# A head's attention scores from one full and one half product, with the high and low parts of the keys stacked on 128 rows

## The chip, the cores and the metric

One core of one Trainium2 chip runs the whole program. The metric is the device time of one execution in microseconds. The kernel before took 1834.66 us, the median of three runs (1833.57 to 1834.83).

## The reference, cut to what matters

One encoder layer on 2048 tokens of width 1024. One input projection feeds three mixers: a gated MLP, windowed attention and a convolution. Their outputs go through one output projection, a layer norm, and then a mixture of 32 experts of which each token takes two. The change concerns the attention:

```
q = z[..., i1:i2]   # 8 heads of 64
k = z[..., i2:i3]   # 2 key heads of 64, each shared by 4 query heads
s = einsum('bnqkgd,bnskd->bnkgqs', qb, kb) * 64 ** -0.5   # a block of 128 queries against 3 blocks of 128 keys
s = where(|rel| <= 128, s + bias, -1e30)
p = softmax(concat([s, sink]))[..., :-1]
o = einsum('bnkgqs,bnskd->bnqkgd', p, vb)
```

All of it is float32. The kernel gets near float32 precision out of fp32r products by splitting an operand into a rounded high part and the remainder, its low part, and by adding three products: high by high, high by low, low by high.

## The kernel before, in words

Three parts run one after the other, each a block with an instruction list for each engine, written out by hand, with semaphores between the engines: `project_tokens`, `attend_tokens` and `run_experts`.

`project_tokens` holds channels on the partitions. Its work is 56 units (two halves of the sequence, each with 7 pairs of weight chunks, two groups of 512 tokens and two sides). TensorE makes 24 products of 512 columns for a unit (L491 to L493) into one of three PSUM banks in turn. A unit's kind says who takes it out of PSUM. A KEY unit holds both key heads, head 0 on partitions 0 to 63 and head 1 on 64 to 127: ScalarE writes the rounded high part, with the bias added, to `k_all[:, 0]` (L970), and VectorE the low part to `k_all[:, 1]` (L776). There are four KEY units, two in each half. A QUERY unit does the same into `q_stage` (L982, L781), and SP stores it to `q_kept` in DRAM (`store_q`, L391). Between its units VectorE works on the convolution, one step for each of 31 taps and two channel groups (L669), a fixed number of steps after each unit (`TAPS_AT`), on the low parts of the next weights (`w_lo`, through the helper at L603), and on scaling and splitting the output weights (L793, and L603 again), which GpSimd loads and stores. TensorE waits for `w_lo` ahead of a unit and for the convolution ahead of its mean (L558). SP issues the loads and stores in the order of the units.

`attend_tokens` takes 16 tiles of 128 queries. At step s, TensorE makes the scores of tile s, transposes the probabilities of tile s-1, makes the output projection of tile s-2 and serves the router for tile s-3. Inside a step it goes four times (`i` from 0 to 3, one query head of each of the two key heads) through `transpose_probs`, `scores` and `project`:

```
for i in range(QPAIRS):
    transpose_probs(attn, i)
    scores(z, i)
    project(out, i)
```

`scores` writes two PSUM banks, `S[0]` and `S[1]`, one for each key head. It makes three products for each head: high by high, high by low, low by high, each over 64 rows, the products of the two heads in turn (L1239). It waits for the tile's queries (`q_landed`) and for VectorE to have read the banks (`scores_read`). VectorE adds the bias and takes the maximum (`read_scores`, L1368), ScalarE makes the exponentials (L1634). SP loads the queries of a tile as one transfer of 512 KB into `q_tile` (`load_q`, L1160), for tiles 0 and 1 already from `project_tokens` (L448), for later tiles when the scores of the tile two before are made.

At the end of `attend_tokens` SP starts the loads of the first expert's weights, into space that `attend_tokens` used, once `wo_filled` and `scores_filled` say that it is free (L1202, L1206). `run_experts` is not touched by the change.

## Time and profile before

| | |
|---|---|
| median of three runs | 1834.66 us |
| the profiled execution's own time | 1834.38 us |
| its span | 1832.6 us |
| TensorE, matmuls (PE) | 1627.7 us, 89% |
| TensorE, weight loads (PEld) | 1277.8 us, 70% |
| VectorE (DVE) | 1338.2 us, 73% |
| ScalarE (ACT) | 930.8 us, 51% |
| GpSimd (POOL) | 307.7 us, 17% |

The span is the time between the first and the last record of the one execution that was profiled, and about 1.8 us lie around it. In rows of the trace, L1239 is line 1239 of the kernel; PE is a product on TensorE and PEld the load of its weights, which runs beside the products; `64*128` is the part of the array that a product uses, rows by columns; SPq is SP's queue of transfers. Starts are in us from the beginning of the span. Products are pipelined, so that one begins before the one ahead of it ends: read the distance from start to start.

### The profile page before, as it was taken

What the parts mean: (1) busy time and instruction counts of PE and PEld (TensorE: products, weight loads), DVE (VectorE), ACT (ScalarE), POOL (GpSimd) and SP (SyncE); (2) the same over time, 40 slices, a digit from 0 to 9 for tenths busy, and PEclk for the clock granted to TensorE, in tenths of its full rate; (3) what the DMA queues carried; (4) which work ended last, traced back from release to release, by engine and by line L of the source; (5) the groups of instructions that cost most, each with busy time, mean ns of one, the idle gap of its engine ahead of it and who ended that gap; (6) DMA issues with size and microseconds to landing.
All of it is one profiled execution on the core that took longest, in us unless ns stands there. A gap on an engine that the chain in (4) does not pass through costs nothing. (4 is left out here: it accounts for less than half of the span.)

```text
span 1832.6 us, 28264 instructions
## 1 busy us (share of the span) xinstructions
PE 1627.7 (89%) x8048; PEld 1277.8 (70%) x8049; DVE 1338.2 (73%) x2015; ACT 930.8 (51%) x1499; POOL 307.7 (17%) x312
## 2 busy tenths in 40 slices
PE   3999888986899999991799999999999999999950
PEld 2777667874567666671678888888888888888840
DVE  5578867894578888885758977785766866656938
ACT  2312362224676666631637766573554655444728
POOL 0000100000100111113121523213122322211213
PEclk9999898997899999995899999999999999999975
DMA  7657765225733333324787989878787888776657
GB/s 303 230 195 251 254 208 192 82 81 166 307 116 116 116 115 116 105 81 174 286 332 230 393 329 364 289 281 311 237 291 251 288 296 252 265 241 197 200 152 318
DMA packets 116608, 412.84 MB, mean 225 GB/s; under 512 B 11919, under 2 KB 48015, under 8 KB 87872
## 3 DMA queue, kind: packets, MB, share of 16 engines
q1 hardware_dynamic: 95792, 342.62, 49.5%
q0 software_dynamic: 19744, 68.20, 14.6%
q10 hardware_dynamic: 1008, 1.22, 0.2%
q8 instruction: 34, 0.56, 0.1%
q14 instruction: 30, 0.25, 0.0%
HBM read 333.29 MB, written 80.81 MB: 226 GB/s over the span
## 5 line engine op out<-in xcount | busy, mean ns | idle before, releaser
L2025 ACT CAST gate_up_hi<-gate_up_raw 128x1024 fp32r (+1 forms) x256 | 265.7, 1053 | 91.5 <-PE psum_up L1966 65.7
L2165 DVE TENSOR_TENSOR gate_up_lo<-gate_up_raw,gate_up_hi 128x1024 fp32r<-128x1024 f32 x256 | 300.4, 1219 | 11.6 <-ACT gate_up_hi L2025 2.5
L491 PE MATMUL proj_bank<-x_hi,w_hi 128*128 128x512 f32 x448 | 182.2, 407 | 22.8 <-DVE w_lo L603 16.0
L493 PE MATMUL proj_bank<-x_hi,w_lo 128*128 128x512 f32 x448 | 177.6, 396 | 0.0
L492 PE MATMUL proj_bank<-x_lo,w_hi 128*128 128x512 f32 x448 | 177.5, 396 | 0.0
L1961 PE MATMUL psum_gate<-gate_up_hi,x_hi 128*128 128x512 f32 x392 | 158.2, 404 | 7.8 <-DVE gate_up_lo L2165 3.9
L1975 PE MATMUL psum_y<-down_hi,h_hi 128*128 128x512 f32 x392 | 158.6, 405 | 4.7 <-DVE h_lo L2165 4.7
L2165 DVE TENSOR_TENSOR down_lo<-down_raw,down_hi 128x1024 fp32r<-128x1024 f32 x128 | 150.7, 1219 | 9.0 <-ACT down_hi L2033 5.2
L669 DVE SCALAR_TENSOR_TENSOR conv<-y_win,cw,conv 128x1008 f32<-128x1008 f32 (+1 forms) x120 | 154.0, 1283 | 3.0
L1962 PE MATMUL psum_gate<-gate_up_lo,x_hi 128*128 128x512 f32 x392 | 154.1, 393 | 0.0
L1976 PE MATMUL psum_y<-down_lo,h_hi 128*128 128x512 f32 x392 | 154.0, 393 | 0.0
L1963 PE MATMUL psum_up<-gate_up_hi,x_hi 128*128 128x512 f32 x392 | 154.0, 393 | 0.0
L1966 PE MATMUL psum_up<-gate_up_hi,x_lo 128*128 128x512 f32 x392 | 153.6, 392 | 0.0
L1965 PE MATMUL psum_gate<-gate_up_hi,x_lo 128*128 128x512 f32 x392 | 153.5, 392 | 0.0
L1964 PE MATMUL psum_up<-gate_up_lo,x_hi 128*128 128x512 f32 x392 | 153.4, 391 | 0.0
L2033 ACT CAST down_hi<-down_raw 128x1024 fp32r<-128x1024 f32 x128 | 134.6, 1056 | 29.5 <-PE psum_y L1979 27.9
L2186 DVE TENSOR_TENSOR hidden<-gate_silu,psum_up 128x512 f32<-128x512 f32 x49 | 33.4, 682 | 138.0 <-ACT gate_silu L2043 138.0
L1912 POOL DMA_INDIRECT x_kept<-y_rows,add_index x49 | 87.2, 1780 | 267.3 <-DVE y_rows L2198 251.4
L491 PEld LDWEIGHTS proj_bank<-x_hi,w_hi 128*128 128x128 f32 x448 | 86.1, 192 | 55.1 <-issue 28.1
L2043 ACT ACTIVATE gate_silu<-psum_gate 128x512 f32<-128x512 f32 x49 | 29.1, 593 | 184.7 <-PE psum_up L1966 184.7
L1979 PE MATMUL psum_y<-down_hi,h_lo 128*128 128x512 f32 x392 | 122.3, 393 | 0.0
L1634 ACT ACTIVATE probs<-probs,neg_max 128x384 f32<-128x384 f32 (+1 forms) x128 | 76.3, 599 | 86.9 <-DVE neg_max L1371 86.9
(292 smaller groups left out, 3327.8 us busy)
## 6 DMA issues: line engine op xcount, KB each, us to landing
gate_up_raw<-in_w_gate_up SPq DMA_DIRECT2D x128, 1024.0 KB, 9.4
down_raw<-in_w_down SPq DMA_DIRECT2D x64, 1024.0 KB, 6.2
x_raw<-in_ada_w SPq DMA_DIRECT2D x16, 1024.0 KB, 4.8
w_raw<-in_w_in SPq DMA_DIRECT2D x28, 512.0 KB, 5.6
x_raw<-in_xT SPq DMA_DIRECT2D x16, 512.0 KB, 9.7
q_kept<-q_stage SPq DMA_DIRECT2D x32, 256.0 KB, 2.8
q_tile<-q_kept SPq DMA_DIRECT2D x16, 512.0 KB, 4.2
wo<-w_out_kept SPq DMA_DIRECT2D x8, 1024.0 KB, 13.3
```

The costliest lines, as they stand in the source:

```text
L491: mm(bank[:, :], w_hi[side][:, k, :], x_hi[m][:, k, :], start=(k == 0), stop=False)
L492: mm(bank[:, :], w_hi[side][:, k, :], x_lo[m][:, k, :], start=False, stop=False)
L493: last = mm(bank[:, :], w_lo[side][:, k, :], x_hi[m][:, k, :], start=False, stop=(k == DC - 1))
L669: stt(out, y_source(h, c, tap), cw[:, c, tap:tap + 1], out, ALU.mult, ALU.add).then_inc(conv_steps, 1)
L1961: mm(G[:, :], x_hi[:, k, :], gu_hi[:, k, gate], start=first, stop=False)
L1962: mm(G[:, :], x_hi[:, k, :], gu_lo[:, k, gate], start=False, stop=False)
L1963: mm(U[:, :], x_hi[:, k, :], gu_hi[:, k, up], start=first, stop=False)
L1966: mm(U[:, :], x_lo[:, k, :], gu_hi[:, k, up], start=False, stop=final).then_inc(gu_chunk_done, 1)
L1975: mm(Y[half][:, :], h_hi[:, c, :], down_hi[:, c, cols], start=(c == 0), stop=False)
L1976: mm(Y[half][:, :], h_hi[:, c, :], down_lo[:, c, cols], start=False, stop=False)
L2025: nc.scalar.copy(gu_hi[:, k, :], raw_chunk(slot, k)).then_inc(gu_high_ready, 1)
L2165: return tt(out, raw, high.bitcast(F32), ALU.subtract)
```

## The change

Queries and keys are laid out anew. `k_all[:, g]` now holds key head g on all 128 partitions: its high part on the 64 partitions on which the head comes out of the projection, its low part on the other 64. The high query part of each head is on both halves of the partitions (`q_twice`), the low query part as before (`q_low`). One product over 128 rows then adds high by high and high by low; one product over 64 rows adds low by high. For a pair of heads that is two products over 128 rows and two over 64.

In a KEY unit ScalarE and VectorE work in two instructions of 64 partitions each, VectorE's low part goes to a new tile `k_low`, and SP copies it from there to the other 64 partitions (`spread_k`), two transfers a unit, at the next unit of its list. VectorE waits for the previous copy ahead of writing `k_low`. The queries of a tile come in five transfers (four of 128 KB, one of 256 KB). In space, `mod_rows` moves into `conv_std`, and `h2T` into the unused end of `x_raw`; one wait for the first (on ScalarE, L902) and the order of two waits of SP (L1202, L1206) go with that.

```diff
+def load_query(sp, io, keep, t):
+    landed = keep["q_landed"][t % 2]
+    for g in range(KV_HEADS):
+        for half in range(2):
+            sp.dma_start(keep["q_twice"][HD * half:HD * half + HD, t % 2, g].rearrange("p a b -> p (a b)").bitcast(F32),
+                         io["q"][t, HD * g:HD * g + HD, 0].rearrange("p a b -> p (a b)")).then_inc(landed, 16)
+    sp.dma_start(keep["q_low"][:, t % 2].rearrange("p a b -> p (a b)").bitcast(F32),
+                 io["q"][t, :, 1].rearrange("p a b -> p (a b)")).then_inc(landed, 16)
...
+        k_low = sb("k_low", [P, HALF])
...
-        mod_rows = sb("mod_rows", [P, 2, HALF])
+        mod_rows = std[:, 0:2 * HALF].rearrange("p (a b) -> p a b", a=2)
...
+            def spread_k(n):
+                h, p, m, side = unit_of(n)
+                cols = slice(HALF * (2 * h + m), HALF * (2 * h + m + 1))
+                sp.wait_ge(dve_emptied, units_up_to(n, EMPTIED_BY_DVE))
+                for g in range(KV_HEADS):
+                    other = HD * (1 - g)
+                    sp.dma_start(k_all[other:other + HD, g, cols].bitcast(F32), k_low[HD * g:HD * g + HD, :]
+                                 ).then_inc(k_spread, 16)
...
+                if n > 0 and kind_of(n - 1) == KEY:
+                    spread_k(n - 1)
                 if n > 0 and kind_of(n - 1) == QUERY:
                     store_q(n - 1)
...
-                        sp.dma_start(keep["q_tile"][:, t].rearrange("p a b c -> p (a b c)").bitcast(F32),
-                                     io["q"][t].rearrange("p a b c -> p (a b c)")).then_inc(keep["q_landed"][t], 16)
+                        load_query(sp, io, keep, t)
...
+            sp.wait_ge(k_spread, 32 * MACROS)
...
-                        stt(k_all[:, 1, cols], bank[:, :], bias, k_all[:, 0, cols].bitcast(F32), ALU.add,
-                            ALU.subtract).then_inc(dve_emptied, 1)
+                        if macro > 0:
+                            dve.wait_ge(k_spread, 32 * macro)
+                        for g in range(KV_HEADS):
+                            own = slice(HD * g, HD * g + HD)
+                            last = stt(k_low[own, :].bitcast(F32R), bank[own, :], bias[own, :],
+                                       k_all[own, g, cols].bitcast(F32), ALU.add, ALU.subtract)
+                        last.then_inc(dve_emptied, 1)
...
+                    if h == 0:
+                        act.wait_ge(rows_stored, 32)
...
-                    af(k_all[:, 0, HALF * macro:HALF * (macro + 1)], bank[:, :], ACT.Identity, bias=bias
-                       ).then_inc(kq_high, 1)
+                    for g in range(KV_HEADS):
+                        own = slice(HD * g, HD * g + HD)
+                        last = af(k_all[own, g, HALF * macro:HALF * (macro + 1)], bank[own, :], ACT.Identity,
+                                  bias=bias[own, :])
+                    last.then_inc(kq_high, 1)
...
-        h2T = sb("h2T", [P, DC, P])
+        h2T = keep["x_raw"][:, B_HEADS * BAND // HALF:DC, :].rearrange("p a b -> p (a b)").rearrange(
+            "p (a b) -> p a b", a=DC)
...
             sp.wait_ge(wo_filled, 2 * TILES)
+            sp.wait_ge(scores_filled, B_HEADS * TILES)
             for piece in range(DC // PIECE):
...
-            sp.wait_ge(scores_filled, B_HEADS * TILES)
             for piece in range(EC // PIECE):
...
-                for at, (ql, kl) in enumerate(((0, 0), (0, 1), (1, 0))):
-                    for g in range(KV_HEADS):
-                        rows = slice(HD * g, HD * g + HD)
-                        last = mm(S[g][:, 0:n], q[rows, t % 2, i, ql, :], k_all[rows, kl, keys],
-                                  start=(at == 0), stop=(at == 2))
-                        if at == 2:
-                            last.then_inc(scores_filled, 1)
+                for g in range(KV_HEADS):
+                    mm(S[g][:, 0:n], q_twice[:, t % 2, g, i, :], k_all[:, g, keys], start=True, stop=False)
+                for g in range(KV_HEADS):
+                    rows = slice(HD * g, HD * g + HD)
+                    mm(S[g][:, 0:n], q_low[rows, t % 2, i, :], k_all[rows, g, keys], start=False, stop=True
+                       ).then_inc(scores_filled, 1)
```

## Rows read from the trace of the kernel before

**Rows 1.** By stage: busy us (count) of PE, PEld, DVE, ACT, POOL; clock, DMA share, GB/s.

```profile
0.00:447.00 447.00, 377.50 (x1738) 288.19 (x1739) 332.01 (x368) 142.28 (x195) 23.34 (x37) 0.96 0.56 194
447.00:476.00 29.00, 17.82 (x78) 10.44 (x78) 10.91 (x48) 18.66 (x55) 0.00 (x0) 0.53 0.94 371
476.00:840.00 364.00, 344.69 (x2061) 244.16 (x2060) 300.11 (x811) 227.01 (x569) 39.62 (x52) 0.99 0.35 119
```

**Rows 2.** TensorE in order of time from 601.3: start, us, what, instructions merged.

```profile
601.32 0.82 PE L1226 MATMUL psum_pT<-const,probs 128*128 128x128 f32 x6
602.07 0.79 PE L1239 MATMUL psum_scores<-k_all,q_tile 64*128 64x384 f32 x6
602.79 0.50 PE L1263 MATMUL psum_wo<-wo,yac_tile 128*128 128x512 f32 x1
603.13 0.39 PE L1264 MATMUL psum_wo<-wo,yac_tile 128*128 128x512 f32 x1
```

**Rows 3.** The same group in three narrow windows, ending at 601.87, 602.1 and 602.4.

```profile
601.65 0.49 PE L1226 MATMUL psum_pT<-const,probs 128*128 128x128 f32 x3
...
602.07 0.45 PE L1239 MATMUL psum_scores<-k_all,q_tile 64*128 64x384 f32 x2
...
602.07 0.62 PE L1239 MATMUL psum_scores<-k_all,q_tile 64*128 64x384 f32 x4
```

**Rows 4.** TensorE in order of time where a step has no scores.

```profile
798.05 0.63 PE L1226 MATMUL psum_pT<-const,probs 128*128 128x128 f32 x4 [0.56 <-ACT pT L1624]
...
798.75 0.40 PE L1264 MATMUL psum_wo<-wo,yb_tile 128*128 128x512 f32 x1
```

**Rows 5.** TensorE going from transposes to tiles of 64 columns.

```profile
605.66 1.03 PE L1292 MATMUL psum_pT<-const,h 128*128 128x128 f32 x8
606.62 1.94 PE L1279 MATMUL psum_o<-pT,v_all 128*64 128x512 f32 x8
```

**Rows 6.** TensorE's waits, 447 to 840 (total, times, longest), and one in order.

```profile
PE psum_scores L1239 <- DVE s_max L1368: 7.4, 9, 2.0
...
597.72 0.79 PE L1239 MATMUL psum_scores<-k_all,q_tile 64*128 64x384 f32 x6 [0.33 <-DVE s_max L1368]
```

**Rows 7.** TensorE at the start of attention; in brackets idle time and what ended it.

```profile
454.40 1.01 PE L1239 MATMUL psum_scores<-k_all,q_tile 64*128 64x256 f32 x6 [0.98 <-DVE s_max L1368]
459.40 1.11 PE L1226 MATMUL psum_pT<-const,probs 128*128 128x128 f32 x4 [3.99 <-ACT probs L1643]
```

**Rows 8.** Instructions on `k_all` and on `mod_rows`: ns min/median/max, first and last start.

```profile
L776 DVE SCALAR_TENSOR_TENSOR k_all<-proj_bank,b_in_cols,k_all x4: 744/746/746, 161.9 to 375.3; 128x512 fp32r<-128x512 f32 x4
...
L809 DVE TENSOR_SCALAR mod_rows<-mod_rows x2: 422/425/428, 109.5 to 178.7; 64x512 f32<-64x512 f32 x1, 128x512 f32<-128x512 f32 x1
```

**Rows 9.** VectorE in order of time, and one of its waits between 155 and 220.

```profile
168.79 1.23 DVE L793 TENSOR_TENSOR gelu_v<-gelu_v,sgu_tmp 128x1024 f32<-128x1024 f32 x1 [1.03 <-DMA gelu_v<-in_w_out]
...
175.02 0.75 DVE L776 SCALAR_TENSOR_TENSOR k_all<-proj_bank,b_in_cols,k_all 128x512 fp32r<-128x512 f32 x1
175.68 1.21 DVE L603 TENSOR_TENSOR gelu_v<-gelu_v,gelu_u 128x1024 fp32r<-128x1024 f32 x1
...
DVE q_stage L781 <- ACT q_stage L982: 0.3, 1, 0.3
```

**Rows 10.** TensorE's products behind a wait for VectorE in the projection stage.

```profile
206.15 0.77 PE L491 MATMUL proj_bank<-x_hi,w_hi 128*128 128x512 f32 x1 [4.25 <-DVE w_lo L603]
...
217.86 5.34 PE L558 MATMUL proj_bank<-conv,const 128*128 128x512 f32 x8 [3.57 <-DVE conv L669]
...
410.59 6.50 PE L558 MATMUL proj_bank<-conv,const 128*128 128x352 f32 x12 [5.12 <-DVE conv L669]
```

**Rows 11.** VectorE's only wait between 356 and 412: total, times, longest.

```profile
DVE w_lo L603 <- ACT w_hi L855: 1.5, 1, 1.5
```

**Rows 12.** ScalarE at the unit behind a KEY unit.

```profile
179.11 0.69 ACT L976 ACTIVATE val_T<-proj_bank,b_in_cols 128x512 f32<-128x512 f32 x1 [3.87 <-PE proj_bank L493]
```

**Rows 13.** Query transfers, from issue to landing: us min/median/max.

```profile
DMA to landing us min/median/max: 3.3/4.2/14.9
```

More of the change, by code:

```diff
@@ L199 @@
 EMPTIED_BY_DVE = (VALUE, KEY, QUERY)
+def load_query(sp, io, keep, t):
[6 more added lines that the diff above has]
+                 io["q"][t, :, 1].rearrange("p a b -> p (a b)")).then_inc(landed, 16)
+QUERY_LANDED = 16 * (2 * KV_HEADS + 1)
 def project_tokens(nc, io, keep):
@@ L287, in project_tokens @@
         q_stored = [sem(f"q_stored_{i}") for i in range(2)]
+        k_spread = sem("k_spread")
         vT_filled, v_eps_ready, v_rstd_ready, v_norm_ready = (
@@ L1073, in attend_tokens @@
         rb = sb("rb", [P, E])
-        q = keep["q_tile"]
+        q_twice, q_low = keep["q_twice"], keep["q_low"]
         yac = sb("yac_tile", [P, 2, 4, 2, P], F32R)
@@ L1159, in load_q @@
                     sp.wait_ge(scores_filled, B_HEADS * (t - 1))
-                sp.dma_start(q[:, t % 2].rearrange("p a b c -> p (a b c)").bitcast(F32),
-                             io["q"][t].rearrange("p a b c -> p (a b c)")).then_inc(q_landed[t % 2], 16)
+                load_query(sp, io, keep, t)
             def load_out(t):
@@ L2272, in build @@
             keep["x_raw"] = mixing.enter_context(nc.sbuf_tensor("x_raw", [P, DC, HALF], F32))
-            keep["q_tile"] = mixing.enter_context(nc.sbuf_tensor("q_tile", [P, 2, QPAIRS, 2, P], F32R))
+            keep["q_twice"] = mixing.enter_context(nc.sbuf_tensor("q_twice", [P, 2, KV_HEADS, QPAIRS, P], F32R))
+            keep["q_low"] = mixing.enter_context(nc.sbuf_tensor("q_low", [P, 2, QPAIRS, P], F32R))
             keep["band_landed"] = mixing.enter_context(nc.semaphore("band_landed"))
@@ L2354 @@
     io["mods"] = nc.dram_tensor("mod_rows_kept", (4, D), F32, kind="Internal").ap()
-    io["q"] = nc.dram_tensor("q_kept", (TILES, P, QPAIRS, 2, P), F32, kind="Internal").ap()
+    io["q"] = nc.dram_tensor("q_kept", (TILES, P, 2, QPAIRS, P), F32, kind="Internal").ap()
     io["ya"] = nc.dram_tensor("ya_kept", (TILES, P, 2, 2, P), F32, kind="Internal").ap()
```

4 lines of the change are left out of this document (2 added, 2 removed).

## The prediction

> **What bounds the kernel now.** I read busy time by stage first, then the order of TensorE's instructions inside one group of scores, then the waits, and last the order of VectorE's instructions where they reach TensorE. By stage [rows 1] the attention stage (476 to 840) has TensorE busy for 344.69 of 364 us at a granted clock of 0.99, so a matmul slot saved or added there is worth its time. The projection stage (0 to 447) has TensorE busy for 377.5 of 447 us and VectorE for 332, with stretches in which VectorE runs without a gap and TensorE waits for it. The expert stage (875 to 1773) is touched by nothing in the change; whatever comes later or earlier before it moves it as a whole.
>
> The change takes aim at the scores: six half products a pair of heads become two full ones and two half ones, which looks like a third fewer. So the first question is what a half product costs.
>
> **The scores on TensorE, in a group that TensorE itself paces.** One group [rows 2]: six transposes from 601.32, the six score products from 602.07, then the output projection from 602.79, whose second product comes at 603.13. The same group cut finer [rows 3]: up to 602.1 two products have started and end at 602.52, up to 602.4 four have and end at 602.69, and all six end at 602.86 (602.07 plus 0.79). So they go in pairs, one head on the upper and one on the lower 64 rows, and each further pair adds 0.17 us. Six half products are three slots already. The full products put each head into a slot of its own, and the last pair shares one: again three slots, 3 x 0.17 = 0.52 us. Saved here: nothing.
>
> What remains of the group is what it costs to go from 128-row tiles to 64-row tiles and back. Six transposes take 6 x 0.11 ([rows 3]: the last three start 0.33 us after the first three). Without scores between, four transposes from 798.05 to the second projection product at 798.75 took 0.70 [rows 4]; two more would make 0.92. With scores it took 603.13 - 601.32 = 1.81. So a group of scores costs 0.89, of which 0.52 is the three slots and 0.37, say 0.19 each, the two changes of tile (the array runs empty, then waits for its first weights). That it is the tile and not the data type: going from transposes to products of 128x64 tiles, float32 both, shows it as well [rows 5] (8 x 0.11 after 605.66 is 606.54, the next start is 606.62), and rows 4, float32 transposes followed by fp32r products of full tiles, hardly do.
>
> After the change a group is transposes, full, full, change of tile, pair, change of tile, projection. Two changes as before: 0.89 as before, and for the groups that TensorE paces I take 0. No row has a full score product, or a change of tile between two products that add into the same bank. Bounds: if the middle change costs nothing (the halves' weights slip in beside the full products) a group is 0.19 shorter; if the full weights' load, 128 columns wide, shows behind the transposes it is up to 0.05 longer. The value is nearest to rows 2, where both changes are seen.
>
> The Trainium skill, "TensorEngine Tiling (Array Packing)", section "Key Properties", says that changing the tiling mode drains the array while tiles of one mode run independently. It speaks against this change: by it the new order keeps both drains and gives up the pairing of two of the products. It gives no price; with the 0.19 of the rows the sum is the one above, and the stamps of rows 3 and 5 agree with it.
>
> **Groups in which TensorE waits for VectorE.** Here the change of tile has moved to a worse place. Where the score products wait for VectorE to free their banks, the array is empty when they are released, so the first change costs only its weight load, not the 0.09 of running empty, and the whole of it lies beside the wait. After the change the release starts a full product (which has its own weight load, as the half pair had), and the change of tile comes behind it, uncovered: +0.19 a group. There are 9 such waits between 447 and 840, 7.4 us in all [rows 6]; the longest is 2.0, and the one at 597.72 shows the pattern that comes back every two tiles. Three of the nine are of the first tile, six later: 6 x 0.19 = +1.1 us. A later TensorE is not caught up with, since it runs without idle time until the next such place.
>
> At the start the clock is half (0.53) [rows 1] and the first tile is a chain: scores, VectorE, scores [rows 7], with TensorE idle for 0.98 us ahead of the fourth group and the first transposes 3.99 us late at 459.40, waiting for the softmax of all four groups. At half clock the change of tile is twice as long in time, some 0.3. The first group's lies beside VectorE's own start; three count: 3 x 0.3 = +0.9 us. Together about +2.0 in this stage; bounds 0 (the release comes early enough) and 3.
>
> **The key units on VectorE.** Keys leave PSUM in two halves of 64 rows in place of one of 128, on ScalarE and on VectorE. Half the rows save no time: L809 took 422 to 428 ns on 64 and on 128 partitions [rows 8]. So one instruction is added on each engine in each of four key units: on VectorE 745 ns each (L776), of which the next starts 0.66 us later (175.02 to 175.68) [rows 9].
> - First half of the sequence: the first of its two key units comes ahead of a gap of 1.03 us at 168.79, in which VectorE is waiting for a transfer of the output weights [rows 9]; that takes in the first 0.66. From 168.79 to TensorE's next waits on VectorE, 4.25 us at 206.15 and 3.57 us at 217.86 [rows 10], its only other gap is 0.3 on ScalarE's query unit [rows 9], which itself comes later with VectorE. So the second unit's addition goes through: +0.66. The bounds are 0.4 and 1.3.
> - Second half: from 356.94 VectorE has no gap until the convolution's last step, through both key units (its one wait in this stretch is the 1.5 us there), and TensorE waits 5.12 us for it at 410.59 [rows 10, 11]. Both additions go through: 2 x 0.66 = +1.3 us.
> What follows each of these waits is a chain in which the wait of one engine ends with the other, up to the end of the stage, so I let both pass: +2.0. If that cover is wrong, it is the other way: a gap later (a transfer that came first anyway) gives some back.
> ScalarE's added instruction (0.69 us for a unit) lies in its idle time (3.87 us ahead of the next unit at 179.11) [rows 12], and VectorE, busy without a gap, comes to the key unit after it: 0, and 0.6 a unit if not covered.
>
> **Transfers and queues.** The low part of the keys now goes through eight more transfers, two a key unit, on SP, behind VectorE's work on that unit. SP waits there; behind it stand the loads of the tokens for the next half, which are read three units on, and the next weights, which wait for VectorE anyway. VectorE's new wait for the previous spread, a key unit and a value unit back, is met. Cost 0; up to 1 if the crowding delays the output weights of rows 9. Each tile of queries comes in five transfers and 768 KB in place of one and 512 KB. From issue to landing the one took 4.2 us at the median, 14.9 at most [rows 13], and it is issued a whole tile (23 us) ahead; the DMA share in this stage is 0.35 [rows 1]. Cost 0. At the start of attention the share is 0.94: the queries of tile 2 are issued when the last scores of tile 0 end (454.40 + 1.01) [rows 7], the old transfer landed at 470.3 at the latest, and they are read from 476, so 256 KB more at 371 GB/s is 0.7 us against 5 us of cover. If they took half as long again (22 us), it would be +2. The scores wait moved ahead of the first expert weights is met earlier than the one before it: 0. The scratch that shares space (h2T, the modulation rows) is read and written at other times: 0.
>
> **Sum.** +2.0 (projection) +2.0 (waited groups and start) + 0 (the other 54 groups) = +4.0 us on 1834.38, the profiled execution's own time (span 1832.6 and 1.8 around it): 1838.4. The median of the runs shown is 0.3 above that execution, so 1838.7.
>
> **The rivals.**
> - *Absorbed.* The key units' extra time falls into later gaps behind 217.86 and the change of tile into VectorE's waits: +0.5 to +2.3, say 1836. For it: every wait named is short and several chains pass through transfers that do not move. Against: rows 10 name VectorE at each of the three waits.
> - *Crowded.* Queries or spread keys land late at the points above, or the stretches at half clock grow with the waits ahead of them (at the start of attention the clock was 0.53 over 29 us). To the forecast's 4.0 come 2 for the queries, 1 for the output weights and, if each of the three waits of rows 10 holds the clock down for about a microsecond more, 3: +10 at the most, +8.6 as its middle, 1843. It decides once the queries of tile 2 land after 476. Against it: the cover of 5 us.
> - *Faster: the middle change of tile is free.* If the half products' weights load while the full ones stream and the array need not run empty between, one of two changes goes in every group. It decides in the 54 paced groups (64 less the 4 of the first tile and the 6 with a wait): 54 x 0.19 = -10.3, with the +2.0 of projection 1826. It falls below today's time from a saving of 0.04 us a group on. Rows 5 speak against it.
> - *Faster: halves weigh as much as full ones.* If each product took a slot, 64 groups x 2 x 0.17 = -22: 1815. Rows 3 exclude it nearly.
>
> **How the numbers follow.** Forecast (+2.5 to +6) 0.46, absorbed 0.27, crowded 0.16, the two faster ones 0.09 and 0.02. The measurement tells about 0.2%, 3.7 us, from no change, so the forecast lies right on that border (1838.3): 0.30 of its 0.46 goes above. Slower: 0.30 + 0.16 and a little, 0.47; within: 0.16 + 0.27, less a little, 0.42; faster 0.11. The range takes the forecast, the absorbed case and the crowded one up to +10: 1834 to 1845.
>
> **What would show it.** Transposes to second projection product still 1.8 us in a paced group, with full products 0.17 apart, and a gap of about 0.19 ahead of the half pair; two instructions of 0.74 in each key unit; TensorE's waits at 206 and 410 longer by 0.7 and 1.3; groups behind a VectorE wait 0.2 longer. I am wrong if the paced groups differ from 1.81 by more than 0.05, since 54 of them multiply it, or if attention starts no later than before.

## The result, and the profile after

The kernel after took 1842.12 us at the median of six runs (1840.73 to 1844.76) beside 1834.74 (1833.57 to 1836.87, six runs) for the kernel before: ratio 1.0040, 95% interval 1.0028 to 1.0052. It is slower by 7.4 us. The forecast was 4.0 slower, 1838.7, in a range of 1834 to 1845.

The profiled execution took 1843.44 us (span 1841.7). By stage, the windows of [rows 1] (busy us of PE, PEld, DVE, ACT, POOL; clock, DMA share, GB/s):

```profile
0.00:447.00 447.00, 378.66 (x1738) 289.04 (x1739) 335.83 (x372) 145.36 (x199) 23.35 (x37) 0.95 0.58 195
447.00:476.00 29.00, 15.41 (x50) 9.52 (x52) 10.17 (x44) 15.18 (x46) 0.00 (x0) 0.50 0.93 333
476.00:840.00 364.00, 351.10 (x1954) 245.29 (x1950) 293.34 (x797) 228.46 (x574) 34.57 (x48) 0.98 0.40 132
```

VectorE has 3.8 us more work in the first stage, and the attention stage has a lower clock. Windows at fixed times mix stages once one kernel is later, so from here on I compare the same product in both kernels.

**A group that TensorE paces.** In order of time, the group that answers to [rows 2]:

```profile
609.38 0.82 PE L1263 MATMUL psum_pT<-const,probs 128*128 128x128 f32 x6
609.96 0.60 PE L1274 MATMUL psum_scores<-k_all,q_twice 128*128 128x384 f32 x2
610.48 0.45 PE L1277 MATMUL psum_scores<-k_all,q_low 64*128 64x384 f32 x2
610.86 0.50 PE L1299 MATMUL psum_wo<-wo,yac_tile 128*128 128x512 f32 x1
611.20 0.40 PE L1300 MATMUL psum_wo<-wo,yac_tile 128*128 128x512 f32 x1
```

Transposes to second projection product is 1.82 us; it was 1.81. Four products in place of six bring nothing, as forecast. It holds for all groups behind 510 us that have no idle time in them: 1.81 is the median of 44 such groups before, 1.82 that of 45 after.

To see where a change of tile is paid, single starts are needed. Narrow windows give them: in the kernel before the second pair (with the first product of the third) and the third pair, then the second full product in the kernel after.

```profile
602.35 0.51 PE L1239 MATMUL psum_scores<-k_all,q_tile 64*128 64x384 f32 x3
602.52 0.33 PE L1239 MATMUL psum_scores<-k_all,q_tile 64*128 64x384 f32 x2
...
610.22 0.34 PE L1274 MATMUL psum_scores<-k_all,q_twice 128*128 128x384 f32 x1
```

Undisturbed steps from start to start are 0.11 us behind a transpose, 0.17 behind a score slot and 0.23 behind a projection product. From the last transpose on, the kernel before has 0.20, 0.28, 0.17, 0.26 and 0.34 (medians of the 44 groups): 0.09 too much ahead of the first pair and 0.10 ahead of the second; 0.09 ahead of the first projection product and 0.11 ahead of the second. So each change of tile is paid in two steps, some 0.2 in all, going in and coming out alike. The kernel after has 0.03, 0.26, 0.27, 0.37 and 0.34. The first full product starts 0.08 early and the next 0.09 late, which cancels. The middle change then shows 0.09 ahead of the half pair, and the 0.37 behind that pair holds the second step of going in (0.10) together with the first of coming out (0.09).

**VectorE's key units.** VectorE around the last key unit, and the product that then waits, which had no wait at this place in the kernel before, in a fence of its own:

```profile
378.44 1.52 DVE L807 SCALAR_TENSOR_TENSOR k_low<-proj_bank,b_in_cols,k_all 64x512 fp32r<-64x512 f32 x2
379.98 1.23 DVE L630 TENSOR_TENSOR w_lo<-w_raw,w_hi 128x1024 fp32r<-128x1024 f32 x1
```

```profile
381.36 0.47 PE L518 MATMUL proj_bank<-x_hi,w_hi 128*128 128x512 f32 x1 [1.78 <-DVE w_lo L630]
```

From the key unit to the next instruction is 1.54 us, where it was 0.66 [rows 9]: +0.88, not +0.66. In the second key unit of each half the instruction ahead of it gives up its overlap too (1.30 and 1.33 us from start to start, 1.19 and 1.22 before), which makes +0.99. The waits of [rows 10] became:

```profile
207.23 0.77 PE L518 MATMUL proj_bank<-x_hi,w_hi 128*128 128x512 f32 x1 [4.47 <-DVE w_lo L630]
...
218.95 3.78 PE L585 MATMUL proj_bank<-conv,const 128*128 128x512 f32 x4 [4.51 <-DVE conv L696]
...
414.76 5.64 PE L585 MATMUL proj_bank<-conv,const 128*128 128x352 f32 x12 [5.09 <-DVE conv L696]
```

The waits at 206 and 410 had been forecast 0.7 and 1.3 us longer. They are 0.2 longer and as long as before. The time is lost all the same, but at other products: 1.78 us at 381, 0.9 more at 218. By 400 us the second half has added 2.0.

**The start of attention**, against [rows 7]:

```profile
450.93 0.77 PE L1274 MATMUL psum_scores<-k_all,q_twice 128*128 128x256 f32 x2 [10.65 <-PEq L218]
...
458.43 0.79 PE L1274 MATMUL psum_scores<-k_all,q_twice 128*128 128x256 f32 x2 [0.99 <-DVE s_max L1404]
459.15 0.58 PE L1277 MATMUL psum_scores<-k_all,q_low 64*128 64x256 f32 x2
```

From full to half products is 0.72 to 0.73 us at half clock. The groups start 2.30 us apart, where it was 1.99, and the waits ahead of them are as long as before (0.99 beside 0.98), so all of the added 0.31 goes through. The first transposes (463.73) start 4.3 us later than before, 0.9 of it added in this stretch.

**What the forecast had not counted.** A group waits for VectorE at 505 to 507, as in the kernel before; but here half clock follows (TensorE in order; then the window behind it, whose clock is the third number from the right):

```profile
507.63 1.01 PE L1274 MATMUL psum_scores<-k_all,q_twice 128*128 128x384 f32 x2 [2.03 <-DVE s_max L1404]
```

```profile
508.00:514.00 6.00, 6.00 (x15) 4.22 (x15) 4.59 (x8) 3.17 (x10) 0.00 (x0) 0.50 0.02 10
```

The kernel before, at the same place:

```profile
503.00 0.79 PE L1239 MATMUL psum_scores<-k_all,q_tile 64*128 64x384 f32 x6 [1.97 <-DVE s_max L1368]
```

```profile
504.00:510.00 6.00, 6.00 (x32) 4.70 (x32) 5.68 (x14) 3.84 (x11) 0.00 (x0) 1.00 0.22 87
```

Stretches of the same kind at 892 and 930 in the expert stage, which the change doesn't touch, cost another 2.4 us in this execution.

### The profile page after: what moved, and what is told of

Read it like the earlier page. It is cut to its first block and busy times, and to the rows that moved or that the text cites. A ratio compares the mean times of both kernels' runs of the same rounds, so it can differ in the third digit from the quotient of the medians.

```text
span 1841.7 us, 28094 instructions
## 1 busy us (share of the span) xinstructions
PE 1636.2 (89%) x7920; PEld 1281.4 (70%) x7921; DVE 1342.4 (73%) x2019; ACT 934.2 (51%) x1503; POOL 309.4 (17%) x312
## 3 DMA queue, kind: packets, MB, share of 16 engines
q10 hardware_dynamic: 1008, 1.22, 0.2%
```

## The ledger of all traces

Each number is how much of a kernel's delay, against the first trace of the kernel before, is added in one stretch: the delay of a product at the stretch's end less that of a product at its start (their starts in the kernel before head the columns; the first column is the delay at 206). "Split" and "staged" say how the keys leave PSUM, then comes the order of the score products. The variants are explained below.

```
                                 at    206-   340-   400-   448-   459-   481-   521-   836-  median of
                                206     340    400    448    459    481    521    836   1000  runs
before, second trace (f1)      +0.5    +0.8      0   +0.2   +0.2      0      0      0      0  1836.1
split, scores as before (e1)   +1.3       0   +2.0   -0.9      0      0   +1.6   +0.3   +0.4  1839.8
after, first trace             +1.1    +1.1   +2.0   -0.8   +0.9   +0.2   +3.2   +0.4   +2.4  1842.1
after, second trace (f2)       +1.7    +0.2   +2.0   -1.2   +0.9      0   +0.5   +0.4      0  1843.7
split, half pair first (e3)    +0.8       0   +2.0   -0.8   +0.2      0   +2.2   -0.2   +0.1  1840.1
split, four full (e4)          +1.0    -0.2   +2.0   -0.9   +0.1   -1.6   +3.6   -4.8   +1.1  1837.4
staged, full pair first (e2)   +0.7    +0.1      0   -0.2   +0.9   +0.5   +1.8   +0.4   +2.0  1842.3
staged, half pair first (f4)   +1.5       0      0   +0.1   +0.2      0   +2.5   -0.2   +0.4  1839.0
staged, four full (f3)         +0.1    +0.2      0   +0.3      0   -0.4   +2.8   -4.7   +1.7  1835.8
before, stop moved (g1)        +0.2    +0.1      0      0      0      0      0      0      0  1835.2
after, stop moved (g2)         +2.0    +1.0   +2.0   -0.7   +1.0   +0.2   +0.7   +0.3   +0.2  1842.3
g3 (f3, stop moved)            +1.1    +2.0      0   +0.1      0   -0.5   +1.5   -4.8   +0.2  1833.3
```

The column 340-400 depends only on the code: 2.0 in all six split kernels, 0 in all others. The columns 448-459 and 521-836 repeat within 0.2 us wherever the score products are the same, except that e1, whose products are those of the kernel before, has +0.3 in the second of them. The columns up to 340, at 481-521 and behind 836 vary between executions of one program: f1, the kernel before unchanged, has +0.8 between 206 and 340. Read the table by columns: the second half's key units are in every split kernel and in no staged one; the start of attention costs 0.9 to 1.0 where a half pair comes behind a full one and 0 to 0.2 elsewhere.

## The experiments

**e1: the kernel before, with only the key units split.**

```diff
-                        stt(k_all[:, 1, cols], bank[:, :], bias, k_all[:, 0, cols].bitcast(F32), ALU.add,
-                            ALU.subtract).then_inc(dve_emptied, 1)
+                        for g in range(KV_HEADS):
+                            own = slice(HD * g, HD * g + HD)
+                            last = stt(k_all[own, 1, cols], bank[own, :], bias[own, :],
+                                       k_all[own, 0, cols].bitcast(F32), ALU.add, ALU.subtract)
+                        last.then_inc(dve_emptied, 1)
...
-                    af(k_all[:, 0, HALF * macro:HALF * (macro + 1)], bank[:, :], ACT.Identity, bias=bias
-                       ).then_inc(kq_high, 1)
+                    for g in range(KV_HEADS):
+                        own = slice(HD * g, HD * g + HD)
+                        last = af(k_all[own, 0, HALF * macro:HALF * (macro + 1)], bank[own, :], ACT.Identity,
+                                  bias=bias[own, :])
+                    last.then_inc(kq_high, 1)
```

> The kernel before, its layout and its score products untouched; only each key unit leaves PSUM in two instructions of 64 rows on ScalarE and on VectorE. Theory A (VectorE's two 64-row instructions do it): VectorE takes 0.9 to 1.0 us more for each key unit, three of the four reach TensorE, so +3 us on the kernel before (2 to 4), with TensorE's wait at 206 longer by about 1.0 and the one at 410 by about 2.0. Theory B (the spread's transfers and SP's new waits do it): there are none here, so 0 to +0.5. Theory C (the clock alone): 0 within the noise of a microsecond or two.

Measured: 1839.78 (nine runs), the kernel before, run beside it, 1835.88 (20 runs), ratio 1.0024 (1.0014 to 1.0034): +3.9, as theory A had it. The two instructions, by tile:

```profile
L778 DVE SCALAR_TENSOR_TENSOR k_all<-proj_bank,b_in_cols,k_all x8: 734/750/757, 161.2 to 378.3; 64x512 fp32r<-64x512 f32 x8
```

As long on 64 partitions as on 128 (744 to 746 in [rows 8]). TensorE's wait at 206 is 1.2 us longer, as expected; the one at 410 is not (5.09), its 2.0 us are again a new wait near 381:

```profile
207.40 0.77 PE L491 MATMUL proj_bank<-x_hi,w_hi 128*128 128x512 f32 x1 [5.41 <-DVE w_lo L603]
```

At the start of attention TensorE is 2.5 us late (first transposes at 461.86, before 459.40). The next 1.6 come at the stop of 505, in a stage whose code is that of before, so in part the +3.9 is half clock that the split alone does not show.

**e2: the kernel after, with keys taken out in one instruction on each engine.** They go to `q_stage`, and four transfers a unit bring both parts to their places (16 in all in place of 8). ScalarE waits for these transfers ahead of query units, which the cut leaves out.

```diff
+                    sp.dma_start(k_all[HD * g:HD * g + HD, g, cols].bitcast(F32), stage[:, 0, :]
+                                 ).then_inc(k_spread[m], 16)
+                    sp.dma_start(k_all[other:other + HD, g, cols].bitcast(F32), stage[:, 1, :]
+                                 ).then_inc(k_spread[m], 16)
...
-                        for g in range(KV_HEADS):
-                            own = slice(HD * g, HD * g + HD)
-                            last = stt(k_low[own, :].bitcast(F32R), bank[own, :], bias[own, :],
-                                       k_all[own, g, cols].bitcast(F32), ALU.add, ALU.subtract)
+                        stage = q_stage[:, macro % 2]
+                        stt(stage[:, 1, :].bitcast(F32R), bank[:, :], bias, stage[:, 0, :], ALU.add, ALU.subtract
+                            ).then_inc(dve_emptied, 1)
```

> The changed kernel, but ScalarE and VectorE each write the keys in one instruction of 128 rows into the query stage, and sixteen transfers in place of eight bring high and low parts to their places. Theory A: 3 us less than the changed kernel (1842.1), so 1839, +4 on the kernel before. Theory B: no less than the changed kernel, 1842 or more, since there are twice as many transfers.

Measured: 1842.33 (five runs), ratio 1.0039 (1.0026 to 1.0053). The 3 us of theory A did not come; by the time alone theory B (no gain, twice the transfers) had it right. Yet VectorE's cost is gone, as theory A said: TensorE's new wait at 381 is gone and the transposes start 1.5 us late in place of 4.3:

```profile
460.94 1.12 PE L1263 MATMUL psum_pT<-const,probs 128*128 128x128 f32 x4 [3.99 <-ACT probs L1679]
```

1.8 us at the stop of 505 and 2.0 in the expert stage then bring the profiled execution to +6.6. So more than half of the loss in this execution is added in columns that vary between executions.

**e3: the kernel after, with the pair of half products first.**

```diff
                 for g in range(KV_HEADS):
-                    mm(S[g][:, 0:n], q_twice[:, t % 2, g, i, :], k_all[:, g, keys], start=True, stop=False)
-                for g in range(KV_HEADS):
                     rows = slice(HD * g, HD * g + HD)
-                    mm(S[g][:, 0:n], q_low[rows, t % 2, i, :], k_all[rows, g, keys], start=False, stop=True
+                    mm(S[g][:, 0:n], q_low[rows, t % 2, i, :], k_all[rows, g, keys], start=True, stop=False)
+                for g in range(KV_HEADS):
+                    mm(S[g][:, 0:n], q_twice[:, t % 2, g, i, :], k_all[:, g, keys], start=False, stop=True
                        ).then_inc(scores_filled, 1)
```

> The changed kernel with the two half products of a group ahead of its two full ones. A group still has two changes of tile, but the first stands where TensorE waits for VectorE anyway, and head 0's scores are complete one slot earlier. If the change of tile inside the waited groups is what costs at the start of attention, the three waited groups of the first tile get 0.3 each back and the earlier scores some 0.2 each: 1.0 to 1.8 us less than the changed kernel, attention's first transposes at most 12.0 us behind its first scores (12.8 in the changed kernel, 11.9 before). The paced groups stay as long (0.92 from the last transpose to the first projection product). Rival: the middle change costs because the halves add into banks just written; then the paced groups get 0.1 shorter, 6 us in all.

Measured: 1840.06 (six runs), ratio 1.0030 (1.0018 to 1.0042), 2.1 us below the kernel after. The last waiting group at the start, and a paced one:

```profile
456.58 0.58 PE L1275 MATMUL psum_scores<-k_all,q_low 64*128 64x256 f32 x2 [0.78 <-DVE s_max L1404]
...
461.67 1.11 PE L1263 MATMUL psum_pT<-const,probs 128*128 128x128 f32 x4 [3.79 <-ACT probs L1679]
...
619.61 0.82 PE L1263 MATMUL psum_pT<-const,probs 128*128 128x128 f32 x6
620.36 0.44 PE L1275 MATMUL psum_scores<-k_all,q_low 64*128 64x384 f32 x2
620.73 0.61 PE L1277 MATMUL psum_scores<-k_all,q_twice 128*128 128x384 f32 x2
621.18 0.40 PE L1299 MATMUL psum_wo<-wo,yb_tile 128*128 128x512 f32 x1
621.41 0.40 PE L1300 MATMUL psum_wo<-wo,yb_tile 128*128 128x512 f32 x1
```

Each wait at the start is 0.2 shorter than in the kernel after (0.78 for 0.99, 3.79 for 4.00), and the stretch 448 to 459 adds 0.2 in place of 0.9. The expectation gave two reasons, and only one of them holds. The groups start 2.08 us apart; less the wait that leaves 1.30, and 1.31 in the kernel after (2.30 less 0.99): the change of tile behind the release is still paid in full. What came back is the shorter wait. Head 0's scores are complete one slot ahead of head 1's, where in the kernel after both are completed by one half pair, and VectorE can begin earlier. e4, which also completes one head after the other, has the same wait of 0.78. The first transposes come 12.09 us behind the first scores (12.0 at most was expected, 12.80 in the kernel after, 11.86 before). The paced group is 1.80 here and 1.81 at the median: the rival is out.

**e4: the kernel after, with four full products.** The low query part is multiplied over all 128 rows, which adds low by low, a product that the reference's three leave out.

```diff
-                    mm(S[g][:, 0:n], q_low[rows, t % 2, i, :], k_all[rows, g, keys], start=False, stop=True
+                    mm(S[g][:, 0:n], q_low[:, t % 2, i, :], k_all[:, g, keys], start=False, stop=True
```

> The changed kernel with the low query part multiplied over all 128 rows too (the other head's low by low part is added, of the size of rounding): four full products, no change of tile. If a change of tile costs 0.19 and a slot 0.17 to 0.18, a group gets 2 x 0.19 - 0.18 = 0.20 shorter: 64 x 0.20 = 13 us less than the changed kernel, 1829, 5 to 6 below the kernel before; from the last transpose to the first projection product 0.72 in place of 0.92. Rival: VectorE (83% busy in this stage) or ScalarE takes over as the bound and half of it is lost: 1835. Rival: the time between products is not a matter of tiles: 1845 or more, a slot longer in each group.

Measured: 1837.44 (eleven runs), ratio 1.0010 (1.0000 to 1.0019), 4.7 below the kernel after, where 13 were expected and 1835 by the rival. A paced group, then TensorE's waits from 510 to 840:

```profile
621.35 0.82 PE L1263 MATMUL psum_pT<-const,probs 128*128 128x128 f32 x6
621.92 0.60 PE L1274 MATMUL psum_scores<-k_all,q_twice 128*128 128x384 f32 x2
622.35 0.51 PE L1276 MATMUL psum_scores<-k_all,q_low 128*128 128x384 f32 x2
622.70 0.39 PE L1298 MATMUL psum_wo<-wo,yb_tile 128*128 128x512 f32 x1
622.93 0.39 PE L1299 MATMUL psum_wo<-wo,yb_tile 128*128 128x512 f32 x1
```

```profile
PE psum_misc L1345 <- ACT logit_parts L1705: 3.8, 7, 0.7
PE psum_pT L1263 <- ACT pT L1659: 3.2, 9, 0.6
PE psum_scores L1274 <- DVE s_max L1403: 2.8, 5, 0.6
```

The kernel before, the same waits:

```profile
PE psum_misc L1310 <- ACT logit_parts L1670: 2.5, 6, 0.4
PE psum_scores L1239 <- DVE s_max L1368: 1.6, 5, 0.3
PE psum_pT L1226 <- ACT pT L1624: 0.8, 2, 0.6
```

The group takes 1.58: 0.24 less than in the kernel after (0.23 at the medians), though it has one slot of 0.17 more. So the two changes of tile cost 0.40 a group. The steps agree with those above: full pair to next pair 0.43 here, 0.52 with a change (+0.09); last pair to projection 0.35 here for two slots, 0.38 there for one (+0.2, in which both changes have a part); first to second projection product 0.23 here, 0.34 there (+0.11). Without changes the group is its undisturbed steps, 6 x 0.11, 4 x 0.17 and 0.23, with nothing over. Against the kernel before, 4.8 us of the gain arrive between 521 and 836. 52 groups by 0.23 would be 12; of the 7 us between, 4.9 are longer waits for ScalarE and VectorE, 9.8 us in place of 4.9 in these three rows.

**f1 and f2: the kernels before and after again, unchanged.** To see what of the traces repeats.

> The kernel before, unchanged, for a second trace. In the first one TensorE stopped for 2.24 us at 500.8 (for VectorE) and the clock stayed at 1.00 behind it; in the kernel after and in the four variants of it the same stop was followed by 2 to 6 us at half clock, which cost 1.6 to 3.2 us. Theory A (the stretch belongs to the change, since TensorE comes there later and at another phase of its work): here the clock stays at 1.00 again, and every product up to 1000 us starts within 0.5 us of the first trace. Theory B (the stretch comes and goes from one execution to the next): here too there may be a half clock stretch of 2 to 6 us behind the stop, +1.5 to +3. Time 1835 to 1836.5 by both.

> The kernel after, unchanged, for a second trace. The part of its loss that lies in the instructions (VectorE's key units, +0.9 each for three of them; start of attention, about +1) must be there again: first transposes of attention 3.5 to 4.5 us later than before. Theory A (stretches at half clock follow every such stop): behind the stop near 505 again 2 to 3 us are lost, and at 884 and 925 again 0.5 and 1.6. Theory B (they come and go): at least one of the three is absent or differs by more than 1 us. Time 1841 to 1843.

Measured, with 1835.05 (27 runs) for the kernel before, run beside them: f1 1836.09 (ten runs), ratio 1.0003 (0.9994 to 1.0013); f2 1843.66 (six runs, 1838.33 to 1844.71), ratio 1.0042 (1.0029 to 1.0055). The profiled execution of f2 is the fastest of its six, 1838.33 us, and its stop at 505 has no half clock behind it:

```profile
506.98 0.61 PE L1274 MATMUL psum_scores<-k_all,q_twice 128*128 128x384 f32 x2 [2.17 <-DVE s_max L1404]
```

```profile
508.00:514.00 6.00, 6.00 (x30) 4.69 (x31) 5.48 (x14) 3.65 (x11) 0.00 (x0) 1.00 0.21 84
```

Nor have the stretches of the expert stage come back. Both traces of the kernel after share what the code adds; between them lie 5.1 us, and the ledger shows 2.7 at the stop and 2.4 in the expert stage. For the kernel after that is theory B: the stretches come and go. f1 has no half clock behind its stop either; its products are 1.6 us late by 459 all the same. The stop's length doesn't decide: 2.17 us here without half clock, 2.03 in the first trace, 1.97 in e1 and 1.96 in e2 with it, 1.97 in both traces of before without it. But the split is uneven: of the eight traces of changed kernels that have the stop, all but f2 have half clock around it, and of the two of the kernel before none. In e4 the half clock even comes first: the window 502 to 504 is at 0.57, behind an earlier wait of 2.85 us for ScalarE, and the stop begins at 503.9. So the stop is not the whole cause.

**f3: keys staged and four full products (adds low by low). f4: keys staged and the half pair first.** The edits are those of e2 with e4, and of e2 with e3.

> Of the kernel after: keys leave PSUM in one instruction of 128 partitions on each engine, into a staging tile, and go to their places by transfers (VectorE's work as before the change), and the low query part is multiplied over all 128 rows too, so that a group of scores is four full products with no change of tile; that adds low by low of the same head's keys, which the reference's three products leave out. Against the variant with four full products alone (1837.4, +1.6 against before) the staging should take back the +2 to +3 of VectorE's key units. Theory A (instruction costs add up): attention starts within 1 us of before, a paced group is 0.12 shorter (0.81 from last transpose to first projection product, 0.92 before), 54 to 60 of them make -6 to -7, of which waits for VectorE and ScalarE give back half: 1833.5. Rival (VectorE and ScalarE bound the attention stage once TensorE is faster, and what is saved ahead of it turns into waits): 1836 to 1838, with TensorE's waits between 476 and 840 longer by 3 us or more.

> Of the kernel after: keys in one instruction of 128 partitions on each engine, staged, and the pair of half products ahead of the two full ones. Both instruction costs of the change are taken away: VectorE's key units and the change of tile behind a wait. Theory A (these two are the cause, and with them goes half of what the clock adds): within 1 us of before at the start of attention, 1836 to 1838. Rival (what is left, the query transfers of 768 KB and the staging transfers, costs by itself, or the later stretches at half clock do not depend on how late TensorE comes): 1839 or more.

Measured: f3 1835.82 (ten runs), ratio 1.0001 (0.9991 to 1.0010), 1.6 below e4 and between theory A (1833.5) and the rival (1836 to 1838); f4 1839.03 (ten runs), ratio 1.0021 (1.0011 to 1.0030), where the rival had 1839 or more. So staging, which takes 2.0 us out of the stretch 340 to 400 every time, changed the median by -1.6 (e4 to f3), -1.0 (e3 to f4) and +0.2 (after to e2). Against the expectation, f4 has neither of the two costs of the code and is still 4 us slower: its trace has +1.5 at 206, which in the other traces ranges from +0.1 to +2.0, and +2.5 at the stop. Part of that 1.5 is ScalarE waiting for transfers (0.7 us longer idle ahead of an instruction at 184.73, and 1.06 us at 203.75, where the kernel before has no wait). Whether the added transfers cause it stays open.

**g1, g2, g3: the stop at 505 taken away.** VectorE is late there for once-only work, five instructions that prepare the rows of the layer norm (5.0 us together). They are moved between its reads of scores of the step before; g1 does it to the kernel before, g2 to the kernel after, g3 to f3.

```diff
                     if i == 0 and out is not None:
                         add_bias(out)
+                    if s == 2 and i == 1:
+                        dve.wait_ge(rows_landed, 64)
+                        tt(h2[:, :], x1_shift[:, :], h2_gain[:, :], ALU.mult).then_inc(setup_steps, 1)
+                    if s == 2 and i == 2:
+                        dve.wait_ge(setup_steps, 3)
+                        tt(h2_shift[:, :], h2_shift[:, :], h2[:, :], ALU.add).then_inc(setup_steps, 1)
+                        tt(h2_gain[:, :], h2_gain[:, :], x1_gain[:, :], ALU.mult).then_inc(setup_steps, 1)
+                    if s == 2 and i == 3:
+                        dve.wait_ge(setup_steps, 5)
+                        for norm_row in (x1_gain, x1_shift):
+                            ts(norm_row[:, :], norm_row[:, :], ALPHA, None, ALU.mult).then_inc(setup_steps, 1)
...
                 if out is not None:
                     shift_mean(out)
-                if s == 2:
...
```

> The kernel before, with one thing moved: VectorE's five instructions that prepare the rows of the layer norm once (L1610 and so on, 5.0 us in all, h and x gain and shift) stand now one, two and two behind its second, third and fourth read of scores of tile 2, where VectorE is idle for about 3 us each, instead of together at the end of that step. There they made TensorE stop for 2.0 us ahead of the second group of tile 3. Theory A (a stop of that length is what puts the clock at risk): the stop goes, 1.5 to 2 us earlier from there on, and no half clock behind it: 1833.5 to 1834.5. Rival (TensorE waits for the same VectorE chain one group later, so it is given back): within 0.5 us of before.

> The kernel after with the same move. In its two traces the stop of 2.0 us at 505 was followed by 2.9 and 0.3 us lost to half clock. Theory A (that stretch follows the stop): no stretch at half clock between 480 and 540, and 1.8 us of the stop back: 3 to 4.5 us less than the kernel after, 1838 to 1840. Rival (the stretch comes from how late or how irregular TensorE's work is since 447, not from this stop): the stretch is there all the same, 1 to 2 us less, 1841.

> The variant with staged keys and four full products a group (it adds low by low of the same keys), with the same move. There the stretch behind the stop cost 2.7 us. Theory A: stop and stretch go, -3 to -4.5, 1831.5 to 1833, faster than the kernel before by 2 to 4 us. Rival (in this variant VectorE and ScalarE bound the attention stage, so the time comes back as waits by 600): within 1 us of the variant without the move, 1835 to 1836.

Measured, with 1835.41 (23 runs) for the kernel before, run beside them: g1 1835.17, ratio 1.0001 (0.9992 to 1.0010); g2 1842.27 (seven runs), 1.0033 (1.0022 to 1.0045); g3 1833.29 (eleven runs), 0.9990 (0.9981 to 0.9999). The long stop is gone, but in g1 the same time comes back as short waits, since the rows that the moved work reads land only at 487.7:

```profile
487.75 1.23 DVE L1589 TENSOR_TENSOR h<-x_shift,h_gain 128x1024 f32<-128x1024 f32 x1 [4.85 <-DMA h_shift<-mod_rows_kept]
```

```profile
490.10 0.79 PE L1239 MATMUL psum_scores<-k_all,q_tile 64*128 64x384 f32 x6 [0.66 <-DVE s_max L1368]
...
502.57 0.85 PE L1226 MATMUL psum_pT<-const,probs 128*128 128x128 f32 x6 [0.92 <-ACT pT L1626]
```

For g1 the rival holds. g2 fits neither theory: its trace has no half clock between 500 and 540 (window 500 to 510 at 1.00, 0.87 in the kernel after), and the stretch 481 to 521 adds 0.7 in place of 3.2; but the median did not fall (1842.3 beside 1842.1 and 1843.7), so this one stop isn't where the median's excess lies, or the time came back elsewhere: this trace has +2.0 at 206 and +1.0 up to 340. g3 is 2.5 us below f3, a little short of theory A (1831.5 to 1833), and the one version measured faster than both kernels, if barely: 2.1 us below before. It too adds low by low.

## Why the prediction was right or wrong

*What bounds it, and the slots.* Right. Six half products were three slots, the new four are three slots, and the paced group went from 1.81 to 1.82; the term of 0 for 54 groups holds.

*The two changes of tile.* Right. The total forecast, 0.37 a group, was near (0.40 by e4), and 0.19 for each change as well: the steps show 0.19 going in and 0.20 coming out in the kernel before. What did not come is the picture of a gap of 0.19 ahead of the half pair. Only 0.09 stands there, and the rest follows ahead of the next product, so that one who looks at the half pair alone takes the middle change for half price. Nor are the full products 0.17 apart at first: the second starts 0.26 behind the first, which started early by as much. That a change of tiling mode drains the array, as the Trainium skill has it ("TensorEngine Tiling (Array Packing)", section "Key Properties"), agrees with a step ahead of the first product at both changes. The rival "the middle change is free" is out.

*Groups that wait for VectorE.* The start of attention was +0.9 and measured +0.9 (0.94 and 0.95 in the two traces, 0.90 in e2), by the mechanism named: 0.31 behind the release in each of three groups. The six later groups were +1.1 and measured +0.4, of which e1 has 0.3 without any change of the products. Each does lose 0.2: the product 598.43 (before) starts at 606.51, 8.1 later, where the group ahead was 7.9 later. What was wrong is "a later TensorE is not caught up with": the next wait is for ScalarE, which is no later, and takes it back:

```profile
605.59 0.62 PE L1274 MATMUL psum_scores<-k_all,q_twice 128*128 128x384 f32 x2 [0.33 <-DVE s_max L1404]
...
618.46 0.41 PE L1346 MATMUL psum_misc<-const,logit_parts 128*128 128x32 f32 x2 [0.24 <-ACT logit_parts L1706]
```

The kernel before had 597.72 and, for the second row, 610.59 with a wait of 0.45: both 7.87 apart again.

*The key units.* Mis-sized: 0.88 and 0.99 a unit, not 0.66. The 0.66 was the distance to the next instruction of 128 partitions, which starts before the one ahead of it ends; that overlap is lost behind both of the two (0.75 and 0.79 from start to start), and in the second unit of each half ahead of them too. Three units make 2.9 for the forecast 2.0. At 206 the split kernels are +0.8 to +2.0 (six traces, mean 1.3), the unsplit ones with the old keys +0.2 and +0.5; in the second half all six have +2.0 by 400, of which 0.7 to 1.2 is given back before 448. At 448 the six split traces are 2.8 late at the mean and the three with the old keys 0.6: net +2.2, near the forecast, by a larger cost and by a give-back, which the forecast had named as its doubt and put at nothing.

*Transfers.* Right as to the queries: no wait for them shows, and they landed after 13.2 and 14.5 us at the longest. VectorE's new wait for the previous spread was met: at most 0.03 us of idle time lies ahead of its key instructions. What the staging transfers of e2 and f4 cost stays open.

*The sum.* The terms of the code that the ledger shows make 2.2 + 0.9 + 0.4 = +3.5 for the forecast 4.0. The measured loss is 7.4. Where the other half comes from is shown in part only. Of the rival "crowded", the transfers did nothing, but its third term, stretches at half clock that grow, has a part: in the first trace the stop and the expert stage add 3.2 and 2.4 us, in the second 0.5 and 0. I had placed it at the waits of [rows 10]; it came at the stop of 503, whose row in the trace of before had no half clock behind it, and in a stage the change does not touch. That these stretches come in some executions and not in others is shown.

How much of the median they make can be estimated, since the mean granted clock of every execution is on record. In the 80 executions of the kernel before that were run with the variants, the median was 1836.0 at a clock of 0.945 (22 executions), 1835.3 at 0.946 (20) and 1834.1 at 0.948 (6). The twelve of the kernel after took 1841.1 and 1841.8 at 0.945, 1840.7 at 0.946, 1839.4 at 0.948. At equal clock the kernel after is thus 5.3 to 5.5 us slower. Its own mean clock is 0.9442, that of before 0.9457, and a straight line through the executions of either kernel loses 0.8 to 0.9 us for each 0.001 less: by this estimate the lower clock carries between 1 and 2 us of the loss, not the 3.4 that the forecast is short. The other 5.3 to 5.5 are more than the ledger's 3.5. e1 has such a remainder with the keys alone: its mean clock is that of before (0.9457 both), it is 3.9 us slower, and only 2.5 late at the start of attention. So about 2 us are placed by no run. The fastest execution of the kernel after, 1838.33 in f2, is only 3.95 above the first trace of before, but that is luck: it met a clock of 0.949, higher than any of those 80.

*The number.* The direction was right and the result lies in the range, but the range reached 1845 only for the sake of the crowded case, two of whose three terms came to nothing. The value itself, 1838.7, was 3.4 short.

## What to carry to other kernels

Count slots, not products: half products that already run in pairs leave nothing to merge, and then only the changes of tile are worth removing. A change of tile behind the release of a wait is paid in full (0.31 us a group here, at half clock), whichever kind of product comes first; what helped was to complete one head's scores ahead of the other's, so that their reader could start. When you price such a change, follow the starts until they are undisturbed again: half of it shows only at the second product. And when one program's executions differ by 5 us, trace it twice before giving a difference of 5 us a cause, and compare executions at the same granted clock.

## What the runs showed of the hardware that I had not expected

- A change between tiles of 128 rows and of 64 rows cost TensorE some 0.2 us at full clock, in either direction: 0.09 ahead of the first product on the new tiles and 0.10 to 0.11 ahead of the second (medians of 44 and 45 groups). Two changes were 0.40 by e4.
- Behind float32 transposes the first full fp32r product started 0.03 us after the last transpose and the second 0.26 after the first; the group was no longer for it (1.58 us in e4 is the sum of its undisturbed steps).
- Two VectorE instructions of 64 partitions took 1.54 us where one of 128 took 0.66 to the next start: half the partitions save nothing, and the overlap with the next instruction is lost too.
- With a stop of 2.0 us the clock fell to half in e1 (1.97 us) and not in the kernel before (1.97 us, twice); the kernel after showed both (2.03 with, 2.17 without). In e4 it had fallen before the stop began, behind an earlier wait of 2.85 us.
